# A gate or branch tile behind each retention head, four fewer beside the placing of the recurrent blocks

### What is the reference?

```python
o_a = dsa_attention(q, k, v, qi, ki, wi)
o_b = rwkv7_time_mix(pb, ...)
o_c = multiscale_pool(pc, pool_w[l], pool_scale[l])
o_d = retention(rq, rk, rv.reshape(b, s, RET_HEADS, RET_VALUE_DIM), rg, ret_gn_g[l])
gates = jax.nn.sigmoid(pg.reshape(b, s, N_BRANCHES, D_MODEL) + gate_b[l])
merged = gates[:, :, 0] * (o_a @ w_branch[l, 0])
merged = merged + gates[:, :, 1] * (o_b @ w_branch[l, 1])
merged = merged + gates[:, :, 2] * (o_c @ w_branch[l, 2])
merged = merged + gates[:, :, 3] * (o_d @ w_branch[l, 3])
```

### Which lines change?

Behind the scores of each retention head (and the output of the head before) TensorE runs one tile of the list, and ScalarE copies it out between the heads' outputs. The first half of the recurrence takes 4 tiles ahead of its placed blocks where it took 8. Every later place of use keeps its number, so 4 tiles are left for the last group norm where 8 were.

```diff
-        FILL_NORM, FILL_PLACED, FILL_ROUND, FILL_RHS, FILL_STATE = 2, (8, 4), 1, 1, 1
+        FILL_HEADS, FILL_NORM, FILL_PLACED, FILL_ROUND, FILL_RHS, FILL_STATE = 1, 2, (4, 4), 1, 1, 1
...
                     if h > 0:
                         retention_out(h - 1)
+                    for label in islice(fill, FILL_HEADS):
+                        project(label)
                 retention_out(7)
                 eng.wait_ge(sem("ret_out_ev"), pe.uses["ret_out_ev"])
                 group_norm(oD, islice(fill, FILL_NORM))
...
             def retention(l, fill):
                 for h in range(8):
                     r = slice(64 * (h % 2), 64 * (h % 2) + 64)
+                    if h == 0:
+                        for label in islice(fill, FILL_HEADS):
+                            projected(label)
                     eng.wait_ge(sem("ret_out_mm"), act.next("ret_out_mm"))
                     eng.activation(oD[r, h // 2, :], PB[4 + h % 2][r, 0:S], ACT.Copy).then_inc(sem("ret_out_ev"), 1)
+                    if h + 1 < 8:
+                        for label in islice(fill, FILL_HEADS):
+                            projected(label)
```

### Where does the old version spend its time?

The page is one execution under the profiler, slowest core; times in us unless marked ns, Lnnn a source line. Parts: engine busy times, 40 slices in busy tenths (PEclk is TensorE's granted clock), DMA queues, the critical chain, the costliest instruction groups (busy, mean ns, idle before and its releaser), DMA issues.

```text
span 3785.1 us, 64666 instructions
## 1 busy us (share of the span) xinstructions
PE 3619.8 (96%) x22310; PEld 3232.5 (85%) x22310; DVE 2531.1 (67%) x5382; ACT 1549.9 (41%) x3138; POOL 304.4 (8%) x430
## 2 busy tenths in 40 slices
PE   8999999999999999999999999999899999999998
PEld 7878889988788899887888888888779888888887
DVE  6535327666353376655798888888536998888887
ACT  4132127441321274313344554555334345544554
POOL 0201100002011000000045000000000180000000
PEclk9999999999899999999999999999999999999999
DMA  7632248776222487612433666666444416666664
GB/s 212 169 87 65 59 123 255 235 207 162 79 65 65 128 253 226 156 56 85 138 93 115 190 192 189 190 191 185 113 116 127 133 57 199 190 192 189 189 192 132
DMA packets 652324, 567.68 MB, mean 150 GB/s; under 512 B 66251, under 2 KB 597722, under 8 KB 651738
## 3 DMA queue, kind: packets, MB, share of 16 engines
q1 hardware_dynamic: 646884, 544.95, 50.8%
q0 software_dynamic: 4960, 19.93, 1.6%
q10 hardware_dynamic: 278, 0.08, 0.0%
HBM read 553.30 MB, written 9.44 MB: 149 GB/s over the span
## 4 chain that ended last, share of the span: by engine, by line
PE 71%; DVE 17%; ACT 5%; issue 4%; DMA 2%; SPq 0%; DVEq 0%; ACTq 0%
PE bank L795 17%; PE bank L815 13%; PE bank L1282 10%; PE bank L1295 4%; PE bank L1296 3%; PE bank L1297 3%; PE bank L1258 3%; PE bank L791 2%; ACT v_high L1944 2%; DVE tab L3009 2%; DVE v_low L3015 2%; DVE bank L2987 2%; PE bank L1243 1%; PE bank L1037 1%; PE bank L1047 1%
## 5 line engine op out<-in xcount | busy, mean ns | idle before, releaser
L795 PE MATMUL bank<-hT,ring 128*128 128x256 f32 (+2 forms) x2064 | 470.8, 385 | 8.1 <-DVE hT L2328 5.6
L795 PEld LDWEIGHTS bank<-hT,ring 128*128 128x128 f32 (+2 forms) x2064 | 388.9, 190 | 73.9 <-issue 15.7
L1282 PE MATMUL bank<-t_high,u_parts 128*128 128x256 f32 x3072 | 427.4, 282 | 4.2 <-DVE u_parts L2994 4.2
L1295 PE MATMUL bank<-v_high,w_low 128*128 128x512 f32 x1024 | 411.1, 401 | 19.4 <-DVE v_low L3015 13.8
L1282 PEld LDWEIGHTS bank<-t_high,u_parts 128*128 128x128 f32 x3072 | 404.8, 189 | 22.5 <-issue 5.0
L1296 PE MATMUL bank<-v_low,w_high 128*128 128x512 f32 x1024 | 407.4, 398 | 0.0
L1297 PE MATMUL bank<-v_high,w_high 128*128 128x512 f32 x1024 | 406.0, 396 | 0.0
L3015 DVE TENSOR_TENSOR v_low<-ring,v_high 128x512 fp32r<-128x512 f32 x512 | 337.2, 690 | 67.8 <-ACT v_high L1944 43.7
L1944 ACT ACTIVATE v_high<-ring 128x512 fp32r<-128x512 f32 x512 | 299.5, 620 | 45.8 <-PE bank L1297 44.2
L1563 ACT ACTIVATE arena<-bank 128x256 f32<-128x256 f32 (+1 forms) x278 | 106.4, 386 | 472.5 <-PE bank L795 265.3
L2131 POOL TENSOR_SCALAR uT<-cst,selT 128x128 f32<-128x128 f32 x256 | 187.5, 742 | 1380.6 <-ACT selT L1885 1375.4
(11 more groups left out here) (430 smaller groups left out, 6326.6 us busy)
## 6 DMA issues: line engine op xcount, KB each, us to landing
ring<-in_peer_v SPq DMA_DIRECT2D x256, 512.0 KB, 3.8
ring<-in_peer_u SPq DMA_DIRECT2D x768, 128.0 KB, 3.7
ring<-in_w_in SPq DMA_DIRECT2D x132, 512.0 KB, 4.0
ring<-in_mlp_up SPq DMA_DIRECT2D x64, 512.0 KB, 4.4
uT<-in_mod_w SPq DMA_DIRECT2D x64, 512.0 KB, 5.0
ring<-in_mlp_down SPq DMA_DIRECT2D x64, 512.0 KB, 4.2
ring<-in_peer_u SPq DMA_DIRECT2D x64, 512.0 KB, 3.7
arena<-in_mod_w POOLq DMA_DIRECT2D x32, 512.0 KB, 4.8
```

Source lines behind the costliest of these rows:

```text
L795: ins = eng.matmul(ps[0:n, 0:width], wv[:, i, :], moving(u * 8 + i), start=(u == 0 and i == 0), stop=(u == count - 1 and i == k - 1))
L1282: ins = eng.matmul(PB[6 + b][:, 0:S], u_parts[:, part, k * P:k * P + P], moving[:, k, :], start=(n == 0), stop=(n == len(products) - 1))
L1295: eng.matmul(ps, w_low[:, b, t], v_high[:, d], start=first, stop=False)
```

### How fast was the old version?

| what | value |
|---|---|
| time, median of 3 runs | 3784.33 us (3783.31 to 3789.53) |
| the profiled execution's own time | 3787.01 us |
| its span | 3785.1 us |
| PE busy | 3619.8 us (96%) |
| DVE busy | 2531.1 us (67%) |
| ACT busy | 1549.9 us (41%) |
| POOL busy | 304.4 us (8%) |
| granted TensorE clock, mean | 0.976 |

### What happened to the run time?

New time over old: 1.0050, so close to no change.

The kernel became slower: 3807.44 us (median of 5 runs, 3801.74 to 3813.16) against 3788.59 us for the kernel before in the same runs; ratio 1.0050, 95% interval 1.0040 to 1.0061. That is 15 to 23 us. In what follows the first and the second of the two layers with retention are layer 1 and layer 2.

The account below looks back on a forecast made before the run. TensorE was taken to bound both layers. Per layer 10.4 + 8.2 - 10.1 = 8.5 us longer, 17 us in both; with 4 to 5 us for clock and at most 3 us relief per layer, 15 us: 3799 us, range 3786 to 3814.

Parts of the forecast that it names:

- The heads gain 10.1 us per layer because the clock comes back: Retention heads: TensorE's own work there falls from 21.00 to 10.9 us at the full clock, 10.1 us gained per layer.
- The clock stays up because dense tiles lie between the heads: Retention heads: a gate or branch tile behind each head brings dense matmuls again, so TensorE's clock was expected to stay up.
- The placing's wait grows by the four tiles, to 13.6 us: Ahead of the placed blocks: TensorE's wait grows from 3.21 to about 13.6 us, 10.4 us of idle time per layer.
- The last group norm ends with 8.2 us of idle time: Last group norm: with four gates fewer, TensorE finishes them at 1264.8 and stands idle for 8.2 us per layer.
- Four such waits cost 4 to 5 us more in clock: Behind the long idle times in both layers: the clock falls, and four waits may cost 4 to 5 us more.
- allowance of 3 us: Relief per layer, at most 3 us: VectorE places blocks with less company from GpSimd, and retention's first wait goes.
- The sum, 17 us plus clock less relief, 15 us: Both layers: 8.5 us longer each, 17 us together; with clock cost and relief, 15 us in all, giving 3799 us.

### Why was the prediction right, and which step was off?

The forecast was slower, 3799 us with a range of 3786 to 3814; measured were 3807.44 us, 18.9 us more than the kernel before. **The main cause is that TensorE stands idle in two places where the moved tiles had covered a chain of VectorE.** In each of the two layers with retention (layer 1 and layer 2) the wait for the recurrence's placed blocks grew from 3.2 to 11.4 us, and a new wait of 8.2 us stands behind the last group norm: 16.4 us per layer and 33 in all. Matmuls at the low clock behind these waits cost some 6.5 us more, and the faster heads gave back 18.3. With the placing shortened alone and no tile in the heads the kernel took 3803.06 us (ratio 1.0045): that is the first wait without the gain. With the four gates of the last group norm put back and four tiles in the heads it took 3789.71 us (1.0006): the first wait against the gain, without the second wait. The retention heads, where the tiles went, had no idle time to fill: TensorE was busy 20.70 of 21.00 us there before the change.

- *The heads gain 10.1 us per layer because the clock comes back.* It measured 9.4 and 8.9 us: the stretch grew from 23.61 and 23.07 us to 34.96 and 34.95 while 20.8 us of tiles came in (four of 3.46 us, four of 1.73). The direction and about the size are right. These figures hold the wait of 0.74 to 0.80 us behind the first head, now covered by a tile, which the forecast had counted elsewhere. I had scaled the whole stretch by the clock of 0.52; a head went from 3.15 to 1.71 us, not to half. I had also called its matmuls short ones on 32 rows; that holds for four of a head's ten, the other six work on 128.
- *The clock stays up because dense tiles lie between the heads.* **This reason failed: one tile is enough.** With one tile behind the first head alone all eight heads ran at a granted clock of 1.00, and the kernel took 3776.27 us (ratio 0.9970). The other seven tiles add nothing to the gain; they only move work away from where it covered a wait. The sum came out near all the same, by luck: the size of the gain didn't hang on this reason.
- *The placing's wait grows by the four tiles, to 13.6 us.* It grew to 11.45 us. VectorE's side became shorter: group norm and placing took 31.5 us where they took 34.8 and 33.8. Before the change GpSimd multiplied gate and branch during the placing, and four of VectorE's ten steps in it were longer: three took 1.20 to 1.22 us where they now take 0.68 or 0.69, and a copy 0.95 where it takes 0.43. That is 2.1 us in each layer, the whole difference between 13.6 and 11.45. The forecast had left this to an allowance of 3 us.
- *The last group norm ends with 8.2 us of idle time.* It measured 8.20 and 8.19 us. ScalarE's root stands behind four gate tiles in both kernels, so the chain kept its length.
- *Four such waits cost 4 to 5 us more in clock.* The branch tiles behind the wait took 15.5 and 16.9 us where they took 14.0, 4.5 us in both layers; the placed blocks of layer 1 added about 2 us. Together that is 6.5 us; the forecast was too small, as layer 1's blocks had run at the full clock before.
- *The sum, 17 us plus clock less relief, 15 us.* The stretches give 20.3 us, the timed runs 15 to 23. The missing 5 us lie mostly in three terms: the heads gained 18.3 us and not 20.2, the clock cost some 6.5 us and not 4.5, and the relief that I had put at 3 us per layer came to 2.1 in the placing, and about 1 us more in layer 1, whose group norm no longer starts at the low clock (its first eight matmuls took 1.99 us where they took 3.15). Under 1 us is left in the rounding and the other stretches.

Here are the steps of VectorE and GpSimd in the placing of layer 2, first of the kernel before, where GpSimd is at work:

```profile
1066.10 0.68 DVE L2612 TENSOR_TENSOR arena<-arena 64x512 f32<-64x512 f32 x1
1066.12 1.24 POOL L2082 TENSOR_TENSOR selT<-arena,selT 128x256 f32<-128x256 f32 x1 [3.64 <-ACT selT L1563]
1066.70 1.21 DVE L2613 TENSOR_TENSOR arena<-arena 64x512 f32<-64x512 f32 x1
1067.44 1.05 POOL L2084 TENSOR_TENSOR arena<-arena,selT 128x256 f32<-128x256 f32 x1
1067.84 1.21 DVE L2614 TENSOR_TENSOR arena<-arena 64x512 f32<-64x512 f32 x1
...
1071.31 1.17 POOL L2082 TENSOR_TENSOR selT<-arena,selT 128x256 f32<-128x256 f32 x1 [2.81 <-ACT selT L1563]
1071.81 1.22 DVE L2615 TENSOR_TENSOR arena<-arena 64x512 f32<-64x512 f32 x1
1072.95 0.95 DVE L2616 COPY arena<-arena 64x512 f32<-64x512 f32 x1
```

and of the kernel after, where it is not:

```profile
1086.80 0.68 DVE L2620 TENSOR_TENSOR arena<-arena 64x512 f32<-64x512 f32 x1
1087.40 0.68 DVE L2621 TENSOR_TENSOR arena<-arena 64x512 f32<-64x512 f32 x1
1088.01 0.68 DVE L2622 TENSOR_TENSOR arena<-arena 64x512 f32<-64x512 f32 x1
...
1091.45 0.69 DVE L2623 TENSOR_TENSOR arena<-arena 64x512 f32<-64x512 f32 x1
1092.05 0.43 DVE L2624 COPY arena<-arena 64x512 f32<-64x512 f32 x1
```

The same operation takes 1.21 us when a step of GpSimd is already under way as it starts, and 0.68 us when none is. The Trainium skill ("SBUF — State Buffer", section on the two separate sides of SBUF) says that a VectorE operation with two inputs in SBUF and a GpSimd operation that reads SBUF take turns at a shared pair of ports, each keeping the other out for its whole length. The trace agrees: 0.53 us more in each of three such VectorE steps, and the one that started 0.02 us ahead of GpSimd's (1066.10) kept its 0.68 us.

### What carries over to other kernels?

A stock of fill is worth most behind the longest waits; count for each place how much of its tiles covers idle time before moving them. A stretch in which an engine is slow but not idle can't hide work. Where only the clock is low in it, try the smallest dose first: here one tile of 3.5 us in the heads gave what eight gave (14.2 us for the heads themselves either way), and the kernel took 3776.27 us against 3787.63 before.

### What did the runs show of the hardware?

The windows and matmuls below are of layer 2, retention: one row of the kernel before, then four of a kernel whose first tile, a gate, stands behind the second head, with the placing shortened.

```profile
1020.00:1040.00 20.00, 19.70 (x66) 15.88 (x64) 3.58 (x8) 2.71 (x8) 0.00 (x0) 0.50 0.00 1
```

```profile
1022.60:1025.00 2.40, 2.34 (x9) 2.16 (x10) 0.56 (x2) 0.38 (x1) 0.00 (x0) 0.53 0.00 0
1028.00:1046.50 18.50, 18.50 (x102) 15.17 (x100) 3.58 (x8) 5.27 (x11) 1.50 (x3) 1.00 0.27 72
```

```profile
1022.66 0.73 PE L1106 MATMUL bank<-arena 128*128 128x128 f32 x2 [0.80 <-DVE arena L2520]
...
1024.04 4.68 PE L795 MATMUL bank<-hT,ring 128*128 128x256 f32 x16
```

A busy TensorE can run at half speed for a whole stage. Before the change the heads followed two waits of 0.36 and 0.74 to 0.80 us, and the granted clock was 0.50 over the next 20 us though TensorE was busy for 19.7 of them. One dense tile of 3.5 us at the start of the stage kept it at 1.00 through all heads, and it did so on either side of the first head's scores. With the first tile behind the second head the clock fell to 0.53 behind the same two waits in this layer, came back while the tile ran (4.6 us from start to start where a gate takes 3.5) and stayed at 1.00; in the retention of layer 1 of that kernel it never fell. The Trainium skill ("TensorE: Matmul & The Clock Gate", section on what is actually happening) says that the slow state is the default and that recent activity releases it. The trace agrees: the clock rose during the dense tile. The runs add that TensorE at 98% busy with short matmuls can stay slow, while the same matmuls, once at the full clock, remain there (17.31 of 17.50 us busy at 1.00 with the one tile).

After waits of 6.0 to 11.5 us the first matmul of the placed blocks took 1.22 us in every run, the length at the low clock; after waits of 3.2 us it took 0.70 us in both layers before the change, and 1.22 us in layer 2 of the kernel with four tiles in the heads and eight ahead of the placed blocks. The eight branch tiles behind the wait of 8.2 us took 1.5 us longer than without it in layer 1 and 2.9 us in layer 2.
